# One group of semaphores for five stages and one for the last two, in place of one group for each stage

**Trace summary.** The page is one execution under the profiler, slowest core; times in us unless marked ns, Lnnn a source line. Parts: engine busy times, 40 slices in busy tenths (PEclk is TensorE's granted clock), DMA queues, the critical chain, the costliest instruction groups (busy, mean ns, idle before and its releaser), DMA issues. The chain is left out here.

```text
span 719.1 us, 16397 instructions; the slowest of 8 cores (707.9 to 719.1 us)
## 1 busy us (share of the span) xinstructions
PE 610.5 (85%) x7072; PEld 491.7 (68%) x7072; DVE 416.5 (58%) x647; ACT 299.8 (42%) x449; POOL 136.9 (19%) x108
## 2 busy tenths in 40 slices
PE   3999999997988797999857888868888568899997
PEld 3788788886975483677624777767777446678885
DVE  4751529545167623565377555445542559799995
ACT  5612110112237634434235454424532345687872
POOL 0122121225000201011054654434500000000000
PEclk9999999999999998999967999879997959999999
DMA  8430101114739570000003000110201049889990
GB/s 234 157 87 30 60 29 59 57 32 123 205 74 276 136 204 0 1 1 1 1 1 120 29 28 9 62 32 4 91 5 61 3 130 312 290 267 333 334 308 29
DMA packets 22534, 75.82 MB, mean 105 GB/s; under 512 B 2624, under 2 KB 3520, under 8 KB 22080
## 3 DMA queue, kind: packets, MB, share of 16 engines
q1 hardware_dynamic: 22320, 74.75, 33.8%
q10 hardware_dynamic: 144, 0.04, 0.0%
HBM read 73.21 MB, written 0.52 MB: 103 GB/s over the span
## 5 line engine op out<-in xcount | busy, mean ns | idle before, releaser
L331 PE MATMUL psum<-u,split 128*128 128x512 f32 (+1 forms) x248 | 93.5, 377 | 14.4 <-DVE u L386 11.1
L562 DVE TENSOR_TENSOR last_split<-kept,last_split 128x1024 fp32r<-128x1024 f32 x80 | 93.3, 1218 | 4.0 <-ACT last_split L557 4.0
L332 PE MATMUL psum<-u,split 128*128 128x512 f32 (+1 forms) x248 | 92.6, 373 | 0.0
L333 PE MATMUL psum<-u,split 128*128 128x512 f32 (+1 forms) x248 | 92.3, 372 | 0.0
L557 ACT ACTIVATE last_split<-kept 128x1024 fp32r<-128x1024 f32 x80 | 78.4, 1052 | 0.0
L277 ACT ACTIVATE split<-raw 128x1024 fp32r<-128x1024 f32 x16 | 17.0, 1061 | 119.3 <-PE psum L333 112.4
L262 POOL TENSOR_TENSOR split<-raw,split 128x1024 fp32r<-128x1024 f32 x16 | 40.4, 2525 | 133.6 <-ACT split L277 133.6
L331 PEld LDWEIGHTS psum<-u,split 128*128 128x128 f32 x248 | 47.4, 191 | 24.3 <-DVE u L386 11.1
L570 PE MATMUL psum<-last_split,own_split 128*128 128x512 f32 x144 | 57.7, 401 | 5.1 <-DVE own_split L2138 2.2
L572 PE MATMUL psum<-last_split,own_split 128*128 128x512 f32 x144 | 56.3, 391 | 0.0
L571 PE MATMUL psum<-last_split,own_split 128*128 128x512 f32 x144 | 56.1, 390 | 0.0
(11 more groups left out here) (306 smaller groups left out, 1309.1 us busy)
## 6 DMA issues: line engine op xcount, KB each, us to landing
kept<-w_last SPq DMA_DIRECT2D x80, 512.0 KB, 7.8
raw<-w_first SPq DMA_DIRECT2D x16, 512.0 KB, 3.8
raw<-w_own SPq DMA_DIRECT2D x12, 512.0 KB, 7.4
tiles_rk<-x SPq DMA_DIRECT2D x8, 512.0 KB, 11.3
attn_tiles<-w_own SPq DMA_DIRECT2D x6, 512.0 KB, 7.6
kept<-w SPq DMA_DIRECT2D x2, 1024.0 KB, 9.8
attn_tiles<-w_tok SPq DMA_DIRECT2D x1, 1120.0 KB, 9.9
tiles_rk<-w_own SPq DMA_DIRECT2D x2, 512.0 KB, 5.6
```

Of the source, the lines that this page charges most:

```text
L331: pe.matmul(out, W[:, s, 0, c, :], hi_of(U)[:, c, cols], start=c == 0, stop=False)
L332: pe.matmul(out, W[:, s, 0, c, :], lo_of(U)[:, c, cols], start=False, stop=False)
L333: last = pe.matmul(out, W[:, s, 1, c, :], hi_of(U)[:, c, cols], start=False, stop=c == KC - 1)
L562: dve.tensor_tensor(self.W[s][:, 1], self.raw[self.raw_slot(u)[0]], self.W[s][:, 0].bitcast(F32), ALU.subtract).then_inc(self.split[s], 1)
```

**Old kernel.**

| | before |
|---|---|
| median of 3 runs | 719.0 us (718.42 to 719.69) |
| the profiled execution: span of its slowest core | 719.1 us |
| spans of the 8 cores in it | 707.9 to 719.1 us |
| TensorE matmul busy | 610.5 us (85%) |
| VectorE busy | 416.5 us (58%) |
| ScalarE busy | 299.8 us (42%) |
| GpSimd busy | 136.9 us (19%) |

**Task.**

```python
u = rms_norm(x, mix_norm[l])
proj = u @ w_in[l]
nsa_p, rwkv_p, gate_p = jnp.split(proj, [NSA_DIM, NSA_DIM + RWKV_MIX_DIM], axis=-1)
y_a = nsa_attention(...)          # compressed, selected and windowed keys
y_b = rwkv7_time_mix(rwkv_p, ...) # state = state*w - (state@kk)(kk*a) + v k
merged = sigmoid(g_a) * (y_a @ w_attn_branch[l]) + sigmoid(g_b) * (y_b @ w_rwkv_branch[l])
x = x + merged @ w_out[l]
h = rms_norm(x, ffn_norm[l])
x = x + jnp.square(jax.nn.relu(h @ w_ffn_up[l])) @ w_ffn_down[l]
```

**Change tried.** A group of semaphores, `m_`, now serves everything up to the end of `attention`, and another, `l_`, serves `rwkv_chunks` and `outputs`; a stage takes its names from the group with a prefix. So the clear and its barrier stand in two places only: between `attention` and `rwkv_chunks`, and at the end. The blocks keep their own barrier, without the drain of GpSimd (`no_gpsimd_drain=True`, in all seven). The one result of GpSimd that a later stage uses directly at its start gets a semaphore (`toklo`), on which TensorE and a load wait. A `Stream` counts its events in one semaphore each in place of one for each slot. The same edit of `sem =` and `block =` is made in all seven stages; it is shown for two.

```diff
+def stage_semaphores(sems, prefix):
+
+    return lambda name: sems(prefix + name)
...
     with ExitStack() as ctx:
-        sem = ctx.enter_context(cleared_semaphores(nc, "u_"))
+        sem = stage_semaphores(sems, "u_")
...
-        block = ctx.enter_context(nc.Block())
+        block = ctx.enter_context(nc.Block(no_gpsimd_drain=True))
...
@@ -267,7 +272,8 @@
                     split_weights(i, s)
             part = TOK_PARTS[0]
             pool.wait_ge(tok_hi, 1)
-            pool.tensor_tensor(TOK_W[:, 1, part], TOK_RAW[:, part], TOK_W[:, 0, part].bitcast(F32), ALU.subtract)
+            pool.tensor_tensor(TOK_W[:, 1, part], TOK_RAW[:, part], TOK_W[:, 0, part].bitcast(F32),
+                               ALU.subtract).then_inc(sem("toklo"), 1)
...
     with ExitStack() as ctx:
-        sem = ctx.enter_context(cleared_semaphores(nc, "t_"))
+        sem = stage_semaphores(sems, "t_")
         product, copied, tanh, hi, lo, used = (sem(n) for n in ("product", "out", "tanh", "hi", "lo", "used"))
-        block = ctx.enter_context(nc.Block())
+        block = ctx.enter_context(nc.Block(no_gpsimd_drain=True))
...
         def _(sp):
             for u in range(ahead):
+                if u == own.early:
+                    sp.wait_ge(sems("u_toklo"), 1)
                 if u == own.early + 3:
                     sp.wait_ge(lo, len(TOK_PARTS) - 1)
                 own.load(sp, u)
@@ -472,6 +480,8 @@
             for k, part in enumerate(TOK_PARTS):
                 if k > 0:
                     pe.wait_ge(lo, k)
+                else:
+                    pe.wait_ge(sems("u_toklo"), 1)
...
-        self.rounded, self.split, self.used = (
-            [self.sem(f"w{n}{s}") for s in range(self.n_split)] for n in ("rounded", "split", "used"))
+        self.rounded, self.split, self.used = (self.sem(f"w{n}") for n in ("rounded", "split", "used"))
...
     def slot(self, u):
-        return u % self.n_split, u // self.n_split
+        return u % self.n_split
...
     def wait_used(self, eng, u):
-        s, turn = self.slot(u)
-        eng.wait_ge(self.used[s], turn + 1)
+        eng.wait_ge(self.used, u + 1)
...
     def round(self, act, u):
-        s, turn = self.slot(u)
         raw, raw_turn = self.raw_slot(u)
         act.wait_ge(self.loaded[raw], 16 * raw_turn + 16)
-        if turn > 0:
-            act.wait_ge(self.used[s], turn)
-        act.activation(self.W[s][:, 0], self.raw[raw], ACT.Copy).then_inc(self.rounded[s], 1)
+        if u >= self.n_split:
+            act.wait_ge(self.used, u - self.n_split + 1)
+        act.activation(self.W[self.slot(u)][:, 0], self.raw[raw], ACT.Copy).then_inc(self.rounded, 1)
 
     def rest(self, dve, u):
-        s, turn = self.slot(u)
-        dve.wait_ge(self.rounded[s], turn + 1)
-        dve.tensor_tensor(self.W[s][:, 1], self.raw[self.raw_slot(u)[0]], self.W[s][:, 0].bitcast(F32),
-                          ALU.subtract).then_inc(self.split[s], 1)
+        W = self.W[self.slot(u)]
+        dve.wait_ge(self.rounded, u + 1)
+        dve.tensor_tensor(W[:, 1], self.raw[self.raw_slot(u)[0]], W[:, 0].bitcast(F32), ALU.subtract).then_inc(self.split, 1)
...
-        s, turn = self.slot(u)
-        pe.wait_ge(self.split[s], turn + 1)
+        W = self.W[self.slot(u)]
+        pe.wait_ge(self.split, u + 1)
...
-        done.then_inc(self.used[s], 1)
+        done.then_inc(self.used, 1)
...
@@ -2225,6 +2230,8 @@
         PS = whole.enter_context(nc.psum_tensor("psum", [P, 8, HALF], F32))
         GATES = first[:, 0:4, 0:HALF]
         mixing = ExitStack()
+        before_chunks = ExitStack()
+        sems = before_chunks.enter_context(cleared_semaphores(nc, "m_"))
         second = sb(mixing, "tiles_v", 6 * 1024)[:, :].rearrange("p (c n) -> p c n", c=6)
         NV = Arena(sb(mixing, "attn_tiles", 8 * 1024 + 8 * TOKC))
         RJ = Tiles(first, second)
@@ -2236,21 +2243,20 @@
             raw = sb(phase, "raw", 3 * UNIT)
             split = sb(phase, "split", 3 * 2 * UNIT, F32R)
             TOK_RAW = NV.at(0, KC, TOKC)
-            tok_loaded = phase.enter_context(cleared_semaphores(nc, "tok_"))("loaded")
+            tok_loaded = sems("tok_loaded")
 
             TOK_W = split[:, 6 * UNIT - 2 * KC * TOKC:].rearrange("p (c x n) -> p x c n", x=2, c=KC)
             DIFF = NV.at(O_VT, 2, T)
-            norm_and_project(nc, A, PS, x, cst_in, par_in, w_first, first, U,
+            norm_and_project(nc, sems, A, PS, x, cst_in, par_in, w_first, first, U,
                              raw[:, 0:2048].rearrange("p (s c n) -> p s c n", s=2, c=KC),
                              split[:, 0:4096].rearrange("p (s x c n) -> p s x c n", s=2, x=2, c=KC), DIFF, NSA, RJ,
                              w_tok, TOK_RAW, TOK_W, tok_loaded)
-            sem = phase.enter_context(cleared_semaphores(nc, "own_"))
-            own = Stream(sem, w_own, raw_slots(raw[:, :]) + [NSA[:, n:n + 2, 0:HALF] for n in (0, 2)],
+            own = Stream(stage_semaphores(sems, "own_"), w_own, raw_slots(raw[:, :]) + [NSA[:, n:n + 2, 0:HALF] for n in (0, 2)],
                          early=[GATES[:, n:n + 2, :] for n in (0, 2)])
             slots = split_slots(split[:, :])
             own.place(slots[2:] + slots[0:2])
             ahead = 7
-            project_tokens(nc, A, PS, VT, U, TOK_RAW, TOK_W, own, ahead)
+            project_tokens(nc, sems, A, PS, VT, U, TOK_RAW, TOK_W, own, ahead)
             Q = A.at(O_RSTD, 2, HALF)
 
             SUM_BY = first[:, 0:4, HALF:HALF + 2 * SUM_ROWS]
@@ -2258,11 +2264,10 @@
             W2 = second[:, 5, HALF + 2 * 32:HALF + 2 * 32 + 2 * HD].rearrange("p (v n) -> p v n", v=2)
             small = [(POS[64 * g:64 * g + 64], pos) for g in range(2)] + [
                 (W2, w2), (SUM_BY, heads_cst[:, 0:N_UNITS * SUM_ROWS].rearrange("p (a n) -> p a n", a=4))]
-            project_own(nc, A, PS, own, ahead, U, NSA, Q, GATES, small)
+            project_own(nc, sems, A, PS, own, ahead, U, NSA, Q, GATES, small)
         kept = Arena(sb(whole, "kept", KEPT, side="right"))
         first_at = {"decay": 0, "rate": 4096, "key": 8192, "turned": 12 * 1024}
-        sem = whole.enter_context(cleared_semaphores(nc, "w_"))
-        last = Stream(sem, w_last, [kept.at(first_at[kind] + 1024 * j, 2, HALF) for kind, j in LAST_SLOTS])
+        first_at = {"decay": 0, "rate": 4096, "key": 8192, "turned": 12 * 1024}
         with ExitStack() as phase:
             WK = Arena(kept.t, sb(phase, "work", WORK - KEPT), KEPT)
             KPAD = WK.at(0, 4, 1024)
@@ -2276,18 +2281,21 @@
             LOW = WK.at(13 * 1024, T)
             SPREAD = WK.at(LATE_AT + HALF, N_UNITS * P)
             LORA = WK.at(WORK - 1024, 2, HALF)
-            compress(nc, A, WK, PS, NSA, KPAD, KPC, VC, masks, MASKS, IDENTB, w1, POS, W2, SUM_BY, GATES,
+            compress(nc, sems, A, WK, PS, NSA, KPAD, KPC, VC, masks, MASKS, IDENTB, w1, POS, W2, SUM_BY, GATES,
                      RJ, SPREAD, heads_cst[:, N_UNITS * SUM_ROWS:], LORA, lora, R)
-            attention(nc, A, WK, PS, NSA, KPAD, KPC, VT, VC, MASKS, IDENTB, first[:, 0:4, ATTN_AT:ATTN_AT + OWN],
+            attention(nc, sems, A, WK, PS, NSA, KPAD, KPC, VT, VC, MASKS, IDENTB, first[:, 0:4, ATTN_AT:ATTN_AT + OWN],
                       R, R_PARTS, SPREAD[0:SUM_ROWS], SPREADB, RJ, LOW)
             GATE_IN = first[:, 0, HALF:HALF + OWN]
-            rwkv_chunks(nc, A, NV, WK, PS, RJ, LOW, LORA, SPREADB, R_PARTS, GATE_IN, last)
+            before_chunks.close()
+            sems = whole.enter_context(cleared_semaphores(nc, "l_"))
+            last = Stream(stage_semaphores(sems, "w_"), w_last, [kept.at(first_at[kind] + 1024 * j, 2, HALF) for kind, j in LAST_SLOTS])
+            rwkv_chunks(nc, sems, A, NV, WK, PS, RJ, LOW, LORA, SPREADB, R_PARTS, GATE_IN, last)
         mixing.close()
         Y = sb(whole, "y_split", 2 * KC * OWN, F32R)[:, :].rearrange("p (x c n) -> p x c n", x=2, c=KC)
         last.place(split_slots(sb(whole, "last_split", 8 * 2 * UNIT, F32R)[:, :]))
         split = sb(whole, "own_split", 3 * 2 * KC * OWN, F32R)[:, :].rearrange("p (a x c n) -> p a x c n", a=3, x=2, c=KC)
         GUP = sb(whole, "gate_up", HALF)[:, :]
-        outputs(nc, A, PS, last, x_own, out, stored, Y, first, GUP, g_up, split, GATE_IN)
+        outputs(nc, sems, A, PS, last, x_own, out, stored, Y, first, GUP, g_up, split, GATE_IN)
 
 
 def tiles(w):
```

More of the change, by code:

```diff
@@ L192, with norm_and_project @@
     ("recent", 13)] + [("recent", i) for i in range(4)]
-def norm_and_project(nc, A, PS, x_in, cst_in, par_in, w_in, X, U, raw, W, DIFF, NSA, RJ, w_tok, TOK_RAW, TOK_W, tok_loaded):
+def norm_and_project(nc, sems, A, PS, x_in, cst_in, par_in, w_in, X, U, raw, W, DIFF, NSA, RJ, w_tok, TOK_RAW, TOK_W, tok_loaded):
     RSTD = A.at(O_RSTD, 1024)
@@ L447, with project_tokens @@
 TOK_PARTS = [slice(c, c + 2) for c in (6, 4, 2, 0)]
-def project_tokens(nc, A, PS, VT, U, RAW, W, own, ahead):
+def project_tokens(nc, sems, A, PS, VT, U, RAW, W, own, ahead):
     RT = A.at(O_RT, NQT)
```

(44 more changed lines are left out.)

**After the run.** The edit saved 0.68% of the run time.

The kernel became faster. The changed kernel takes 712.7 us in the median of 22 runs, and the kernel before, run beside it, 718.3 us. The ratio of the two is 0.9932, with a 95% interval from 0.9909 to 0.9955: 4.9 us less (718.3 x 0.0068), with bounds of 3.2 and 6.5 us. The medians are of all runs and lie 5.6 us apart; the ratio leaves out runs in which the cores of one die ran some per cent slower, which happened with both kernels.

A forecast was written before the change was run, and what follows sets the result against it. No engine's throughput was taken to bound the kernel at the change; all engines stand still at stage ends. Savings of 2.7, 0.5 and 0.4 us sum to 3.6 us, so 719.0 becomes 715.4 us, range 714.0 to 717.2 us.

The forecast's parts named there:

- All engines stand at a stage's end, so what goes there counts in full: At each stage end: the clear and second barrier stop the whole core, so nothing off the path hides their time.
- Eight clears with drain and barrier go, 2.7 us, and 0.5 us of clearing: At eight removed clears: 0.09 us of drain and 0.25 us of barrier each, 2.7 us; some 0.5 us of clearing saved.
- The clears that stay become long, about 0.8 us each: Behind attention and at the end: clear time grows with the number of semaphores, to about 0.8 us each.
- GpSimd's drain in seven blocks is worth 0.4 us: In seven blocks: leaving out GpSimd's drain saves some 0.4 us, an estimate priced like the shortest drain shown, 60 ns.
- The clock was counted only as a risk: In the long stages: earlier starts might meet a lower granted TensorE clock and eat the gain, 718.5 us; no separate chance.
- The single counts give nothing: In the streams: single counts follow the same order of events, so they were given no gain.

**Why the gain was larger than forecast, and where the forecast failed.**

The main cause of the measured 4.9 us (3.2 to 6.5) is that eight of the ten clears, each with GpSimd's drain ahead and a barrier of all engines behind, are gone, and the core stands still for less time: the six stretches between the seven stages, in which no engine works, fell from 6.22 to 3.24 us in sum, on every core alike, and the end grew by nearly 0.2 us. That is 2.8 us. A second part comes with it: TensorE keeps its full clock more often in `project_tokens` and `compress`, two of the stages that follow a shortened standstill.

- **All engines stand at a stage's end, so what goes there counts in full.** Right. The stretches are the same on all cores to 0.02 us, no engine has work in them, and no stage became longer for their going.
- **Eight clears with drain and barrier go, 2.7 us, and 0.5 us of clearing.** Nearly right: with the groups merged and GpSimd's drain at the blocks' ends kept, the stretches fell by 3.39 us and the end grew by 0.5 us (from the last store's issue 4.2 us in place of 3.7), so 2.9 us of the forecast 3.2 us.
- **The clears that stay become long, about 0.8 us each.** Right within 0.15 us: 0.66 and 0.80 us, from 1.89 us for the ten to 1.46 us for the two. The stretch behind attention grew from 0.79 to 1.52 us.
- **GpSimd's drain in seven blocks is worth 0.4 us.** Wrong: taking it out gave nothing. Putting the drain back into the changed kernel made the six stretches 0.41 us shorter (2.83 against 3.24 us) and the end 0.4 us longer. Between the stages the sign was wrong: the drain ended 1.1 us or more before the last engine's work, so it was never what the barrier waited for, and without it the barrier takes another form that costs 0.05 to 0.09 us more. I had priced an instruction by its duration without asking what ended last.
- **The clock was counted only as a risk.** This was the missing term, put at nothing in the sum. The forecast let an earlier start eat the gain by a lower clock; the runs show the opposite. Without the idle stretches, project_tokens takes 25.3 to 25.7 us in the three kernels that keep all ten clears and TensorE's standstill (the one before, it with single counts, and it with single counts and no drain), and 24.9 us in the changed kernel, with and without the drain; compress takes 31.0 to 31.5 against 29.8 to 30.5 us. That is 0.6 us, and 0.8 to 1.1 us, as means over the cores with a standard error near 0.25 us. In project_tokens a fall to 1.2 GHz lasts some three us and costs 1.5 us of the stage; the change makes it rarer (8 of 16 cores kept the full clock, where 2 of 24 did), it does not shorten it. That a shorter standstill of TensorE can bring this about was shown at project_tokens: with every clear kept and twelve matmuls put into TensorE's wait (2.6 us became 1.2 us), 8 of 8 cores kept the full clock, where 2 of 8 did. That the 2.0 us which the change leaves there do it by their length is not shown. At compress the other side points the same way: with the standstill raised from 1.8 to 3.5 us by barriers alone, 2 of 8 cores kept the full clock, and 10 of 14 without; these are few cores.
- **The single counts give nothing.** No run speaks against it: alone they left the stretches at 6.20 us and the ratio at 1.0012 (0.9925 to 1.0099).
- **The range.** 714.0 to 717.2 us was laid around a level of 719.0 us from three runs that agreed within 1.3 us. Twenty-two runs have a median of 718.3 us, and leaving out one at 748 us they lie between 713.3 and 723.1 us. The miss of 2.7 us (715.4 forecast, 712.7 measured) is in three parts: 1.3 us by which the gain of 4.9 us passed the 3.6 us, 0.7 us of level, and 0.7 us by which the medians of all runs lie further apart (5.6 us) than the ratio says. Read as a gain, the range ran from 1.8 to 5.0 us and held the 4.9; as a time it was narrower than the kernel's own scatter.

In sum 2.8 us of idle time and 1.4 to 1.7 us of clock are 4.2 to 4.5 us, inside the measured interval. The forecast 3.6 us had 0.8 us too much idle time and none of the clock, so that it came as near as it did is in part luck. The times of the other stages, without the stretches, do not move by more than 0.4 us when the kernels with and without the clears are pooled (without the cores in which a stage's clock was far below that of the others, and without project_own of the one kernel in which its clock was low in 7 of 8 cores): the recurrence, which was 3.7 us shorter in the first pair of profiles, takes 220.0 us over four kernels with the clears and 219.8 us over three without. What stays open is why project_tokens kept its full clock in 4 of 8 cores with a standstill of 2.7 us made by barriers, and only in 2 of 24 with 2.6 us and more in the kernels with clears; the length of the standstill alone doesn't set it there.

**What to carry to other kernels.**

A join of all engines costs what stands between the last work and the first work, read on a timeline: here 0.34 us for a barrier, and drain, clear and barrier together 0.4 to 1.0 us. Fewer clears of more semaphores save the barriers and little of the clearing. A drain of an engine that ends early cost nothing at these stage ends, so look up which engine's end the barrier waits for before taking one out. Where TensorE waits at such a place for another engine's last work, ask what its clock does after the restart: here that was worth about half as much as the idle time that went. A few matmuls in the wait kept the clock of one stage without touching the barrier, but the time of the whole kernel (a ratio of 0.9964, interval 0.9926 to 1.0002) doesn't show that it gained.

**What the runs showed of the hardware.**

- Between two stages of the changed kernel a block's end without GpSimd's drain is slower than one with it, by 0.05 to 0.09 us at each of the six places (at four of them 0.26 to 0.27 us became 0.32 to 0.35 us). At the end of the kernel the one with the drain is 0.4 us slower.
- A range clear takes 44 ns for the group with a single semaphore, 522 ns for the largest group of before, 658 and 803 ns for the two of after.
- After a standstill of 2.0 us TensorE's clock fell to 1.2 GHz in some cores and not in others of the same execution, and in one of them only after it had worked again for about 1 us.
- Barriers of all engines in a row cost 0.34 us each: twenty-four more of them made 8.1 us of idle time. The kernel with them was 2.85% slower than the one before, in part because attention, inside which none of them stands, ran at a clock of 0.71 to 0.81 in four of the eight cores. Whether the barriers brought that on isn't shown: attention ran at 0.74 and 0.75 in two cores of a kernel without them too.
